# Expert weight loads of a mixture-of-experts stage: whole tiles by turns on two DMA queues, or each tile shared by partitions

## The edit

Every load from n = 13 to n = 91 becomes two transfers: SyncE issues partitions 0 to 63, ScalarE partitions 64 to 127, each where it issued its own loads before. Both raise the buffer's semaphore by 16, so `landed_of` now counts two parts for such a load. Loads 0 to 12 and 92 to 95 stay as they were.

```diff
-        FIRST_BY_ACT, LAST_WHOLE = STREAM + 2, 3 * GROUP * GROUPS - GROUP
-
-        def by_act(n):
-
-            return n % 2 == 1 and FIRST_BY_ACT <= n < LAST_WHOLE
+        FIRST_SHARED, LAST_WHOLE = STREAM + 2, 3 * GROUP * GROUPS - GROUP
+
+        def shared(n):
+
+            return FIRST_SHARED <= n < LAST_WHOLE
+
+        def load_share(eng, n, half):
+
+            r = slice(64 * half, 64 * half + 64)
+            eng.dma_start(stream[n % STREAM][r, :], weights_of(n)[r, :]).then_inc(moe_landed[n % STREAM], 16)
 
         def landed_of(n):
 
-            return 16 * (n // STREAM + 1 + (n >= STREAM and n % STREAM < 2 or n % STREAM in (4, 7, 8, 10))) + 16 * (n >= STREAM and n % STREAM < 2)
+            parts = {m: 3 if STREAM <= m < STREAM + 2 else 2 if m in (4, 7, 8, 10) or shared(m) else 1
+                     for m in range(n % STREAM, n + 1, STREAM)}
+            return 16 * sum(parts.values())
...
-                        if n in (STREAM, STREAM + 1) or by_act(n):
+                        if n in (STREAM, STREAM + 1):
                             continue
...
+                        elif shared(n):
+                            load_share(sp, n, 0)
                         elif (g, kind) != (GROUPS - 1, 2):
                             sp.dma_start(stream[n % STREAM], weights_of(n)).then_inc(moe_landed[n % STREAM], 16)
...
                     n = load_no(g, kind, e) + STREAM
-                    if by_act(n):
-                        act.dma_start(stream[n % STREAM], weights_of(n)).then_inc(moe_landed[n % STREAM], 16)
+                    if shared(n):
+                        load_share(act, n, 1)
```

## What the kernel has to compute

```python
def expert_block(args):
    xb, e = args
    hid = jax.nn.silu(xb @ w_gate[e]) * (xb @ w_up[e])
    return hid @ w_down[e]

out_pad = lax.map(expert_block, (x_pad.reshape(n_blocks, EXPERT_BLOCK, d), block_expert)).reshape(n_rows, d)
out = out_pad[dest] * flat_gate[order][:, None].astype(out_pad.dtype)
y = jnp.zeros((t, d), out.dtype).at[token_of].add(out)
```

## Where the time went without the edit

| | us |
|---|---|
| median of 3 runs (lowest to highest) | 1090.35 (1089.58 to 1092.8) |
| the profiled execution's own time | 1090.95 |
| its span in the profile | 1089.2 |
| TensorE matmul busy in the span | 916.4 (84%) |
| VectorE / ScalarE / GpSimd busy | 439.2 / 170.2 / 251.5 |
| HBM read over the span | 289.56 MB, mean 267 GB/s |

### Profiler output for the unedited kernel

The page is one execution under the profiler, slowest core; times in us unless marked ns, Lnnn a source line. Parts: engine busy times, 40 slices in busy tenths (PEclk is TensorE's granted clock), DMA queues, the critical chain, the costliest instruction groups (busy, mean ns, idle before and its releaser), DMA issues.

```text
span 1089.2 us, 12786 instructions
## 1 busy us (share of the span) xinstructions
PE 916.4 (84%) x5113; PEld 572.1 (53%) x5113; DVE 439.2 (40%) x1039; ACT 170.2 (16%) x378; POOL 251.5 (23%) x366
## 2 busy tenths in 40 slices
PE   8999999999999999999999997666575665574757
PEld 4774487889999878864545663121222121131312
DVE  4747836662678737858544333010101000010101
ACT  2123223431001022013213230000000000000000
POOL 3634044044865949920000000000000000000000
PEclk9999999999999999999999999878788888697889
DMA  8536242232555254525437869999999999999996
GB/s 314 186 126 222 82 150 84 100 127 80 180 187 214 80 187 176 178 78 194 155 129 269 319 241 395 428 427 429 425 430 426 428 427 428 428 427 429 426 422 270
DMA packets 66249, 291.45 MB, mean 268 GB/s; under 512 B 9159, under 2 KB 13070, under 8 KB 53390
## 3 DMA queue, kind: packets, MB, share of 16 engines
q1 hardware_dynamic: 59616, 205.91, 49.6%
q10 hardware_dynamic: 6574, 84.70, 18.3%
HBM read 289.56 MB, written 1.05 MB: 267 GB/s over the span
## 4 chain that ended last, share of the span: by engine, by line
PE 65%; DMA 26%; DVE 4%; another core or an unknown queue 2%; ACT 1%; issue 1%; SPq 0%; DVEq 0%; ACTq 0%
DMA ring<-in_w_e_up_dram 13%; PE ACC L558 12%; PE ACC L716 10%; DMA BIG<-in_w_e_up_dram 9%; PE PAIR L1190 8%; PE ACC L713 7%; PE ACC L573 6%; PE ACC L597 5%; DMA PJ<-in_w_e_up_dram 4%; PE ACC L1068 3%; PE PAIR L608 2%; PE PAIR L1221 2%; PE ACC L757 1%; PE PAIR L757 1%
## 5 line engine op out<-in xcount | busy, mean ns | idle before, releaser
L1465 POOL TENSOR_TENSOR ring<-ring 128x256 f32<-128x256 f32 x272 | 212.4, 811 | 154.6 <-PE ACC L713 72.0
L1190 PE MATMUL PAIR<-ring,R 128*32 128x512 f32 x400 | 132.2, 715 | 41.2 <-DMA BIG<-in_w_e_up_dram 21.1
L2597 DVE SCALAR_TENSOR_TENSOR GB<-GB,PAIR 128x512 f32<-128x512 f32 x8 | 5.5, 687 | 229.9 <-ACT GB L1872 229.9
L1190 PE MATMUL PAIR<-BIG,R 128*32 128x512 f32 x176 | 66.0, 754 | 20.7 <-DMA PJ<-in_w_e_up_dram 20.7
L1190 PE MATMUL PAIR<-R 128*32 128x512 f32 x176 | 59.6, 696 | 26.4 <-DMA ring<-in_w_e_up_dram 11.5
L558 PE MATMUL ACC<-ring,BIG 128*128 128x512 f32 (+2 forms) x192 | 78.1, 559 | 0.5 <-DVE R L2422 0.5
L1221 PE MATMUL PAIR<-ring,BIG 128*32 128x512 f32 x160 | 61.0, 705 | 18.7 <-DMA R<-in_w_e_down_dram 11.0
L1190 PE MATMUL PAIR<-SQE,R 128*32 128x512 f32 x112 | 62.0, 717 | 17.3 <-DMA ring<-in_w_e_up_dram 10.0
L573 PE MATMUL ACC<-BIG,ring 128*128 128x256 f32 (+1 forms) x336 | 75.8, 382 | 0.6 <-DVE R L2067 0.6
L1190 PEld LDWEIGHTS PAIR<-ring,R 128*32 128x32 f32 x400 | 31.2, 129 | 74.6 <-issue 74.6
L573 PEld LDWEIGHTS ACC<-BIG,ring 128*128 128x128 f32 (+1 forms) x336 | 61.3, 186 | 12.2 <-issue 3.1
(11 more groups left out here) (407 smaller groups left out, 1498.2 us busy)
## 6 DMA issues: line engine op xcount, KB each, us to landing
ring<-in_w_in_dram SPq DMA_DIRECT2D x20, 2048.0 KB, 7.8
ring<-in_w_e_gate_dram SPq DMA_DIRECT2D x8, 2048.0 KB, 39.4
ring<-in_w_e_gate_dram ACTq DMA_DIRECT2D x6, 2048.0 KB, 27.9
ring<-in_w_e_up_dram SPq DMA_DIRECT2D x5, 2048.0 KB, 42.4
ring<-in_w_e_up_dram ACTq DMA_DIRECT2D x5, 2048.0 KB, 24.2
ring<-in_w_ckv_dram SPq DMA_DIRECT2D x4, 2048.0 KB, 8.0
R<-in_w_e_gate_dram ACTq DMA_DIRECT2D x4, 2048.0 KB, 28.5
PJ<-in_w_e_down_dram SPq DMA_DIRECT2D x4, 2048.0 KB, 41.1
```

What stands on the lines that cost most here:

```text
L1190: mm = nc.tensor.matmul(bank[r, :], M_xt[:, k, r], w[e][:, k, :], start=(k == 0), stop=(k == KD - 1))
L1465: ins = g.tensor_tensor(out[:, k, :], a[:, k, :], b[:, k, :], op)
```

## Forecast, written ahead of the run

The prediction took DMA transfers to bound the kernel from the 700th microsecond to the last loads. It summed 1090.35 + 2.6 (packets) - 0.6 (evener queues) to about 1092.4 us, range 1087.5 to 1099.5.

## Timing with the edit

Run time went up by 23.5%.

The changed kernel takes 1350.89 us in the median of four runs (1338.31 to 1363.01) against 1089.96 us in the runs of before beside it. The ratio is 1.2347, with a 95% interval of 1.2319 to 1.2374; it leaves out the run of 1363.01 us, which lies over 1.5% above the fastest. The profiled execution after is the fastest run (1338.31 us) and has a span of 1336.6 us, before 1089.2: 247.4 us more.

What follows compares the result with a forecast made beforehand.

Steps and rivals of the forecast that it cites:

- transfers bind the expert stage: From the 700th microsecond to the last loads, transfers bind the kernel, with DMA engines busy throughout at 427 to 428 GB/s.
- The step that failed: For the 79 loads n = 13 to 91: no byte more, only one more closing packet per engine and load, 2.6 us.
- The estimate of 33 ns for each packet: On the saturated DMA engines, each added packet costs 33 ns, so 79 of them add 2.6 us.
- ScalarE's extra issues: ScalarE's added issues of shared loads lie beside waits for transfers and cost nothing.
- The gain of up to 1.0 us from evener queues: In the last stretches, even queues might lift 418 and 410 GB/s to 427, worth 0.4 + 0.6 = 1.0 us.
- The rival for a loss: SyncE's last 3 MB, without the other half in flight, at half of 427 GB/s: 7 us more, 1099 us; slower 0.35.

## Review

### Why the prediction was wrong

The main cause: a transfer that writes only partitions 0 to 63 runs at half of the rate of one that writes all 128, and with partitions 64 to 127 written beside it by the other queue only part of the rate comes back. In the stretch that is bound by transfers the rate fell from 427 to 264 GB/s with the DMA engines busy all the time, and its 170 MB took 646 us where they had taken 399. These 247 us are the whole of what the profiled execution became longer (1089.2 to 1336.6 us).

That it is the set of partitions, the runs show one by one. With each load shared between the same two queues by columns, so that both transfers write all 128 partitions, the kernel took 1095.77 us at 421 GB/s. With each load whole on one queue, but in two transfers of 64 partitions, it took 1384.62 us. With only partitions 0 to 63 loaded, half of the bytes, it took 1108.85 us at 206 GB/s; with only partitions 32 to 95, as many bytes and rows, 904.23 us at 420 GB/s. Where rows 0 to 63 of the weights were read but written to partitions 32 to 95 the time was 904.97 us; with rows 32 to 95 written to partitions 0 to 63 it was 1108.34 us. No run loads partitions 64 to 127 alone; in the changed kernel ScalarE's queue brings only these, and from 800 to 840 us it took 49.8% of the engines' time for 403 packets, where SyncE's took 50.9% for 405.

The Trainium skill's page "SBUF — State Buffer", section "Door 1: The DMA port swizzle (why `[64,N]` ≈ `[32,N]`)", has an account that fits. By it, a partition's number decides which of 16 ports a transfer uses; partitions 0 to 63 reach eight of them, with a limit of about 218 GB/s, and all 128 reach sixteen. The 206 GB/s measured here stay under that limit, and the 420 GB/s for partitions 32 to 95 agree too, which by that section's table of ports touch all sixteen. The traces show these rates, not the ports. The same page of the Trainium skill, section "Can I just issue two DMAs to hit both halves?", reports that two transfers, one from partition 0 and one from 64, gained only 6% over one. Here two queues with opposite halves got 264 GB/s against 206, 28% more; the measurement decides, and it is still far from 427.

Point by point:

- That transfers bind the expert stage was right: TensorE's work in the stretch was 244 us before and 247 after, and the time followed the rate.
- The step that failed: the change moves no byte more, so the prediction charged it one more closing packet (a packet under 512 B, one for each transfer and engine) for each load, and nothing else. It took the 427 GB/s of whole loads over to transfers of 64 partitions. The rows of before showed that rate only for transfers to all 128 partitions, and that all engines are busy says nothing of how fast a busy engine gets on. They were as busy after the change, at 264 GB/s.
- The estimate of 33 ns for each packet, 2.6 us in the sum, seems about four times too large. With each load shared by columns each engine had 711 packets more and the kernel took 5.4 us more. If the packets are the whole of it, that is 7.6 ns for each, and 79 closing packets would be 0.6 us. That run also has the same two issues for each load, so ScalarE's extra issues, which the prediction put at nothing, cost no more than these 5.4 us.
- The gain of up to 1.0 us from evener queues, of which the sum took 0.6 without saying why, was not seen apart: with the loads shared by columns the queues were even too, and the kernel came out 5.4 us slower.
- The rival for a loss named the right cause, half of the partitions at half of the rate, but only for the last 3 MB, which SyncE's queue would bring alone, and only where the other half isn't in flight: 7 us. SyncE's queue did stay alone at the end, at 205 GB/s from 1285 to 1293 us. But the loss was there from the first shared loads on, with both halves in flight (252 GB/s from 700 to 720 us), and that made it 247 us. To price this rival, the whole 166 MB should have been put at half of the rate as an upper bound: 388 us more. The prediction gave a slower kernel a chance of 0.35 and let its range end at 1099.5 us, which was far too narrow.

Two things stay open. The first is why two opposite halves get 264 GB/s and neither 206 nor 427. Both queues were served evenly (50.9% and 49.8%); that the engines often work at the same half at the same moment would give a rate between the two, but no run here shows that. The second is why the changed kernel's own runs spread from 1338.31 to 1363.01 us, where those of before lie between 1089.04 and 1092.8 us.

### What to carry to other kernels

When transfers bind, let each transfer write all partitions: to share a load between queues, cut it by columns (1095.77 us here) and not into partitions 0 to 63 and 64 to 127 (1350.89 us). Where only 64 partitions can be written, it matters which: 32 to 95 went at 420 GB/s and 0 to 63 at 206. Busy DMA engines are no sign of a full rate, so read GB/s beside the share, and take a rate over to a changed transfer only if it writes the same partitions. Sharing by columns had no gain of its own either: with whole loads by turns the engines were already busy all the time.

### What was not expected of the hardware

- Sixty-four partitions are not one case: 0 to 63 took 206 GB/s, 32 to 95 took 420 GB/s, with the same bytes, rows and number of transfers.
- TensorE's sets got faster when it hardly had to wait for loads. In the run with partitions 32 to 95 the granted clock was 1.00 from 660 to 850 us, the level of 2.4 GHz, and a set of 64 matmuls took 7.07 us; in the kernel before, with waits ahead of most sets, it was 0.75 to 0.87 in the 50 us stretches from 700 to 1000 us, between the levels of 1.2 and 2.4 GHz, and the set near the end took 9.64 us. So that run ended at 904.23 us, below the 930 to 990 us that were expected of it.
